# When the right sides of the HGRN2 levels are made: one level ahead of long VectorE work

## The chip, the cores and the metric

The kernel runs on one core of one Trainium2 chip. The metric is device time in microseconds (us), the median of several executions. Engines are named TensorE (PE in the profile, PEld for its weight loads), VectorE (DVE), ScalarE (ACT), GpSimd (POOL) and SyncE (SP). Each engine takes its instructions in the order in which they were issued to it, and an instruction that waits for a semaphore holds up all behind it on that engine.

## The reference, cut to what matters

The whole computation is a transformer of two blocks, 512 tokens wide 1024. The part that the change touches is the HGRN2 mixer of the second block: 8 heads of 128 features, a linear recurrence with a decay of its own for each feature and token, computed in chunks:

```python
bc = jnp.cumsum(gc, axis=2)                       # sums of the log forget gates
diff = bc[:, :, :, None, :] - bc[:, :, None, :, :]
decay = jnp.exp(jnp.where(mask[:, :, None], diff, NEG))
a = jnp.einsum('bhtd,bhsd,bhtsd->bhts', qc, kc, decay)
o = (jnp.einsum('bhtd,bhdv->bhtv', qc * jnp.exp(bc), s_st)
     + jnp.einsum('bhts,bhsv->bhtv', a, vc))
```

After it come a norm over each head, a gate, the output projection, and a mixture of experts (MoE).

## The kernel before

Everything of the mixer lies in one stage, `stage_h`. The features of a head are the 128 partitions, the 512 tokens the free axis, in four tiles of 128.

**Levels.** The matrix `a` inside a tile of 128 tokens cannot be one matrix product, since the decay depends on feature, source and target. It is split into 8 levels. Level 0 is the diagonal. At level `j` from 1 to 7 the tile is cut into blocks of `2**j` tokens, and only pairs with the source in the early half of a block and the target in the late half are made. With the decay taken against the last token of the early half it falls apart into a left side (k times a decay) and a right side (q times a decay), and one product of the two is all that level's pairs. Each level of each head passes through five steps:

- GpSimd subtracts the sum at the block's middle (`diff`, L2934), into one of four decay buffers. It first waits until the right side four levels before has been made (`q_ready`), because that one read the buffer.
- ScalarE takes the exponentials (`decays`, L2822 and L2823).
- GpSimd makes the left side (L2956), once TensorE has multiplied the level two before (two buffers). VectorE makes the right side (`times`, L3021), and counts `q_ready`.
- TensorE multiplies them (16 matmuls with 64 columns each, through the helper line L261) into one of two banks. For this it waits for both sides and for the bank.
- VectorE copies the level's pairs into the attention tile under a mask (`take`, L2999, and L3001 for level 0).

**Beside the levels.** TensorE also makes the projections of later heads, in pairs of blocks with seven products instead of eight; up to two products stand in front of each level (`H_BESIDE`). GpSimd makes their weight combinations (L443; L619 for the output projection that follows), ScalarE and VectorE put their parts together (L468, L499). Behind level 3 TensorE multiplies the values of the previous head. Directly behind level 5 it makes the six products between different tiles of 128 tokens (`products`), for which it waits for four VectorE instructions (L3074, L3075, L3076, L3078; the semaphore is `cross_in`).

**VectorE's order.** All of this is an order written out by hand. In a head from 2 to 6, before the change, it is:

- `j` = 3: `times(3)`, `take(2)`, additions of the pair (L499), then `sums` of the next head (an addition L2989, a running sum L2990, a copy L2992), then half of `finish` of the head two before (L3013, L3014)
- `j` = 4: `times(4)`, `take(3)`, the other half of `finish`, then the four instructions of `cross_in`
- `j` = 5: `times(5)`, `take(4)`, `take_values` (L3006, the previous head's result out of its bank)
- `j` = 6 and 7: `times`, `take`, additions; then `forget` of a later head

`sums` and `finish` start only in head 1 and head 2. In the last head, 7, there is no `sums`; `finish` of head 5 stands at `j` = 1 and 2, and at `j` = 3 and 5 stand sums for the output projection (`quads.sum_first`, L623, and `quads.sum_chunk`, L631 to L633). The first two products of that projection, which TensorE makes ahead of level 4 of the last head, need both halves of that `finish`.

In head 6 the last gate block but one is projected with 32 matmuls of 512 columns between levels 4 and 5, in head 7 the last one between levels 1 and 2. On ScalarE's queue of head 6 the square of the previous head's result (L723) stands in front of the reading of that gate block (L2779) and of the exponentials of level 1 of head 7. The square waits for `take_values`.

Of the kernel before, what the change touches and what calls it, by code (L numbers as in the profile page):

```python
# [20 lines left out]
HEADS = 8  # L21
# [91 lines left out]
def rows(i, n):  # L113
    return slice(i * n, (i + 1) * n)
# [715 lines left out]
def give(eng, ins, sem, count, by=1):  # L830

    ins.then_inc(sem, by)
    eng.wait_ge(sem, count)
# [1751 lines left out]
def stage_h(m):  # L2585
# [58 lines left out]
    with nc.Block() as block:  # L2644
# [330 lines left out]
        def _(dve):  # L2975
            step = m.vlink.on(dve)

            def forget(h):
                dve.wait_ge(m.evac, out_of("f", h))
                k, f, lo = k_of(h), b_of(h), lo_of(h)  # L2980
                step(nc.vector.tensor_scalar(k, k, oml[:, h:h + 1], None, ALU.mult))
                step(nc.vector.tensor_scalar(f, f, oml[:, h:h + 1], lb[:, h:h + 1], ALU.mult, ALU.add))
                step(nc.vector.tensor_scalar(lo, f, F_FLOOR, LN_EDGE, ALU.max, ALU.min))
                give(dve, nc.vector.tensor_scalar(f, f, LN_EDGE, None, ALU.max), log_in, h + 1)

            def sums(h):
                dve.wait_ge(log_out, h + 1)
                f = b_of(h)
                step(nc.vector.tensor_tensor(f, f, lo_of(h), ALU.add))  # L2989
                step(nc.vector.tensor_tensor_scan(out=W[:, 10, :], data0=m.c("restart"), data1=f, initial=0.0,  # L2990
                                                  op0=ALU.mult, op1=ALU.add))
                give(dve, nc.vector.tensor_copy(f, W[:, 10, :]), b_ready, h + 1)  # L2992

            def take(h, j):
                n = h * LEVELS + j
                dve.wait_ge(level_done, n + 1)
                mask, got = m.lvl[:, j:j + 1, :].broadcast_to([P, ST, P]), ps[:, 2 + n % 2, :]
                if j:
                    last = nc.vector.copy_predicated(late4(atts[h % 2], j), late4(mask, j), dense4(got, j))  # L2999
                else:  # L3000
                    last = nc.vector.copy_predicated(atts[h % 2], mask, tile4(got))  # L3001
                give(dve, last, level_out, n + 1)

            def take_values(h):
                dve.wait_ge(head_done, h + 1)
                give(dve, nc.vector.tensor_copy(A[:, h, :], ps[:, 6, :]), m.norm_in, norms[h].in_k)  # L3006

            def finish(h, i):
                half = rows(i, S // 2)
                y, std = A[:, h, half], norms[h].std[:, half]  # L3010
                dve.wait_ge(m.norm_std, norms[h].k)
                dve.wait_ge(m.evac, out_of("g", h))
                step(nc.vector.scalar_tensor_tensor(y, y, m.p("h_norm", h), std, ALU.mult, ALU.mult))  # L3013
                give(dve, nc.vector.tensor_tensor(y, y, g_of(h)[:, half], ALU.mult), head_out, 2 * h + i + 1)  # L3014

            def times(h, j):
                n = h * 7 + j
                dve.wait_ge(e_ready, n)
                if j == 1:
                    dve.wait_ge(m.evac, out_of("q", h))  # L3020
                give(dve, nc.vector.tensor_tensor(dense(H[:, 2 + n % 2, :], j), late(q_of(h), j), late(decay(n), j),  # L3021
                                                  ALU.mult), q_ready, n)

            def add(h, j):
                which = {P2: C11, P5: C22, P4: C21}
                for n, i in beside(h, j):
                    if i + 1 in which:
                        pairs.add(dve, n, which[i + 1], tiles(n))
# [16 lines left out]
            inputs(S4)  # L3045
            sums(0)
            forget(1)
            for h in range(HEADS):
                q, k = q_of(h), k_of(h)
                times(h, 1)  # L3050
                if h == 0:
                    sums(1)
                else:
                    take(h - 1, LEVELS - 1)
                step(nc.vector.memset(atts[h % 2], 0.0))
                take(h, 0)
                finishes = 1 if h == HEADS - 1 else 3
                for j in range(1, LEVELS):
                    if j > 1:
                        times(h, j)  # L3060
                        take(h, j - 1)
                        add(h, j - 1)
                    if 0 < h < HEADS - 1 and j == 3:
                        sums(h + 1)
                    if h > 1 and finishes <= j <= finishes + 1:
                        finish(h - 2, j - finishes)
                    if h == HEADS - 1 and j == 3:
                        dve.wait_ge(m.blocks_done, pairs.blocks_no(pairs.n - 1))
                        quads.sum_first(dve)
                    if h == HEADS - 1 and j == 5:  # L3070
                        quads.sum_chunk(dve, 0)
                    if j == 4:
                        dve.wait_ge(edge_in, h + 1)
                        step(nc.vector.tensor_tensor(q1[:, P:], q[:, P:], eq[:, P:], ALU.mult))  # L3074
                        step(nc.vector.tensor_tensor(k1[:, 0:3 * P], k[:, 0:3 * P], ek[:, 0:3 * P], ALU.mult))  # L3075
                        step(nc.vector.tensor_scalar(ek[:, rows(3, P)], q1[:, rows(3, P)], eq[:, 3 * P - 1:3 * P],  # L3076
                                                     None, ALU.mult))
                        give(dve, nc.vector.tensor_scalar(k0, k1[:, 0:P], eq[:, 2 * P - 1:2 * P], None, ALU.mult),  # L3078
                             cross_in, h + 1)
                    if h and j == VALUES + 2:  # L3080
                        take_values(h - 1)
                    if h + 2 < HEADS and j == 7:
                        forget(h + 2)
# [769 lines left out]
```

## Time and profile before

| what | value |
|---|---|
| median of 3 runs | 1935.07 us (1929.24 to 1937.03) |
| profiled execution, its own time | 1934.42 us |
| span of the profile, first to last instruction | 1932.5 us |
| TensorE busy | 1893.2 us, 98% of the span |
| VectorE, ScalarE, GpSimd busy | 47%, 30%, 38% |
| mean granted TensorE clock | 0.994 of full speed |

A timeline row gives the start, the duration, the engine, the line of the kernel, the operation, what it writes and reads, and how many instructions were merged into the row. Brackets at its end hold the time for which the engine stood idle before it and what is taken to have ended that; "issue" means that the profile names no cause. Starts are us from the start of the span. The heads run from about 1027 to 1290 us.

### The profile page before, as it was taken

The numbers are of one execution on the slowest core, as the hardware profiler recorded it, in microseconds if no ns is written. First come the engines' busy times: TensorE is split into PE (matmuls) and PEld (weight loads), VectorE is DVE, ScalarE is ACT, GpSimd is POOL, SyncE is SP. The second block draws the span as 40 slices with busy tenths as digits, with TensorE's granted clock in tenths as the row PEclk, the third lists the DMA queues.
The fourth block names the chain that finished last, engine by engine and source line by source line (L and its number), as shares of the span: only waits on it lengthen the run. The fifth ranks groups of instructions, "written<-read, shape, count | busy, mean of one in ns | idle before, by whom it ended". The sixth has DMA issues, their size and how long they took to land. (4 is left out here: it accounts for less than half of the span.)

```text
span 1932.5 us, 36862 instructions
## 1 busy us (share of the span) xinstructions
PE 1893.2 (98%) x15078; PEld 1629.3 (84%) x15078; DVE 912.4 (47%) x1225; ACT 578.6 (30%) x1234; POOL 727.9 (38%) x624
## 2 busy tenths in 40 slices
PE   9999999999999999999999999999999999999997
PEld 8778745888887888888877887778999999999996
DVE  3898687677565455444436777765100000000023
ACT  1443213455533111110036657543120211111102
POOL 5755522565544434444526777651300000000011
PEclk9999999999999999999999999999999999999999
DMA  9213750222215666631212111201957578778893
GB/s 332 91 55 142 266 206 25 81 98 88 83 44 198 212 205 214 217 121 60 103 66 67 67 56 61 74 13 70 322 207 248 197 233 276 256 262 334 336 348 155
DMA packets 82824, 313.58 MB, mean 162 GB/s; under 512 B 10121, under 2 KB 10641, under 8 KB 82529
## 3 DMA queue, kind: packets, MB, share of 16 engines
q1 hardware_dynamic: 75952, 289.73, 42.5%
q0 software_dynamic: 4464, 14.35, 2.1%
q10 hardware_dynamic: 2241, 7.14, 1.0%
q8 instruction: 122, 2.00, 0.4%
q14 instruction: 45, 0.37, 0.1%
HBM read 301.43 MB, written 9.75 MB: 161 GB/s over the span
## 5 line engine op out<-in xcount | busy, mean ns | idle before, releaser
L261 PE MATMUL banks<-sb_act,sb_ring 128*64 128x112 f32 (+9 forms) x5088 | 620.9, 300 | 1.2 <-ACT sb_ring L468 0.7
L261 PEld LDWEIGHTS banks<-sb_act,sb_ring 128*128 128x128 f32 (+1 forms) x5088 | 592.4, 174 | 23.2 <-issue 4.5
L261 PE MATMUL banks<-sb_x_norm,sb_ring 128*128 128x256 f32 (+3 forms) x1616 | 330.9, 403 | 3.4 <-ACT sb_ring L468 2.3
L261 PEld LDWEIGHTS banks<-sb_x_norm,sb_ring 128*128 128x128 f32 (+1 forms) x1616 | 242.4, 171 | 66.3 <-issue 29.6
L3730 DVE TENSOR_TENSOR sb_act<-sb_work,banks 128x192 f32<-128x192 f32 (+7 forms) x88 | 27.2, 309 | 482.7 <-PE banks L261 475.4
L443 POOL TENSOR_TENSOR sb_ring<-sb_ring 128x512 f32<-128x512 f32 x146 | 206.7, 1415 | 104.2 <-PE banks L261 53.7
L261 PE MATMUL banks<-sb_work,sb_ring 128*64 128x256 f32 (+2 forms) x1124 | 231.6, 407 | 3.2 <-ACT sb_ring L468 2.1
L261 PEld LDWEIGHTS banks<-sb_work,sb_ring 128*128 128x128 f32 (+1 forms) x1124 | 155.9, 165 | 56.9 <-issue 34.6
L3261 POOL DMA_INDIRECT sb_work<-first_expert_rows,sb_table x8 | 7.5, 939 | 442.9 <-DMA first_expert_rows<-sb_x_norm 440.8
L3532 ACT ACTIVATE sb_work<-banks 128x192 f32<-128x192 f32 (+7 forms) x88 | 25.8, 294 | 295.2 <-PE banks L261 293.2
L2370 ACT ACTIVATE sb_work<-banks 128x256 f32<-128x256 f32 x84 | 32.3, 384 | 216.8 <-PE banks L261 216.8
L499 POOL TENSOR_TENSOR sb_act<-sb_act,sb_ring 128x256 f32<-128x256 f32 x75 | 71.3, 951 | 66.8 <-ACT sb_act L468 59.2
L261 PEld LDWEIGHTS banks<-sb_ring,sb_act 128*128 128x128 f32 (+2 forms) x1136 | 89.5, 155 | 5.0 <-issue 4.8
L261 PE MATMUL banks<-sb_ring,sb_act 128*128 128x128 f32 (+2 forms) x1136 | 92.0, 274 | 0.3 <-DVE sb_act L3730 0.3
L261 PE MATMUL banks<-sb_x_res,sb_ring 128*128 128x256 f32 (+2 forms) x362 | 90.7, 405 | 0.8 <-PEq L2265 0.5
L261 PE MATMUL banks<-sb_work 128*128 128x256 f32 (+1 forms) x528 | 91.5, 340 | 0.0
L857 DVE SCALAR_TENSOR_TENSOR sb_act<-sb_act,sb_cond 128x1024 f32<-128x1024 f32 x63 | 84.3, 1338 | 6.4 <-DMA sb_act<-in_cond_w 3.7
L261 PEld LDWEIGHTS banks<-sb_act 128*64 128x64 f32 (+1 forms) x1176 | 69.7, 143 | 20.5 <-issue 12.3
L261 PE MATMUL banks<-sb_act 128*64 128x64 f32 (+3 forms) x1176 | 76.7, 248 | 9.6 <-issue 8.7
L261 PEld LDWEIGHTS banks<-sb_work 128*128 128x128 f32 (+1 forms) x528 | 74.4, 171 | 8.7
L2414 POOL TENSOR_TENSOR sb_work<-sb_ring 128x512 f32<-128x512 f32 x21 | 26.6, 1268 | 142.5 <-PE banks L261 138.2
L261 PEld LDWEIGHTS banks<-sb_x_res,sb_ring 128*128 128x128 f32 (+1 forms) x362 | 66.2, 187 | 16.3 <-issue 8.1
(530 smaller groups left out, 2589.2 us busy)
## 6 DMA issues: line engine op xcount, KB each, us to landing
sb_ring<-in_w_moe_up SPq DMA_DIRECT2D x176, 512.0 KB, 4.7
sb_ring<-in_w_moe_down SPq DMA_DIRECT2D x64, 704.0 KB, 6.5
sb_act<-in_cond_w SPq DMA_DIRECT2D x84, 512.0 KB, 3.7
sb_ring<-in_w_ffn_up SPq DMA_DIRECT2D x44, 512.0 KB, 5.1
sb_ring<-in_w_h_in SPq DMA_DIRECT2D x32, 512.0 KB, 4.3
sb_ring<-in_w_in SPq DMA_DIRECT2D x28, 512.0 KB, 6.2
sb_ring<-in_w_m_in SPq DMA_DIRECT2D x24, 512.0 KB, 4.0
sb_ring<-in_w_ffn_down SPq DMA_DIRECT2D x16, 704.0 KB, 5.4
```

The costliest lines, as they stand in the source:

```text
L261: last = m.nc.tensor.matmul(out[part], weights[:, part], act, start=start, stop=stop, skip_group_check=skip)
L443: made = lambda a, b, out: give(pool, m.nc.gpsimd.tensor_tensor(out, a, b, ALU.subtract), m.combined, self.weights_no(j, which))
L499: made = lambda out, x, y: give(eng, engine.tensor_tensor(self.halves(out), x, y, ALU.add), m.added, self.added_no(j, which))
L857: step(m.nc.vector.scalar_tensor_tensor(out, src, w, out, ALU.mult, ALU.add))
L2370: nc.scalar.activation(part, bank(j, i), ACT.Copy).then_inc(partials, 1)
L2414: made = lambda a, b, out, n: give(pool, nc.gpsimd.tensor_tensor(out, a, b, ALU.subtract), combined, weights_no(j, n))
L3261: nc.gpsimd.indirect_dma_start(got[2 * t + j], None, table, bass.IndirectOffsetOnAxis(ap=m.table[:, c:c + 1], axis=0)).then_inc(got_sem[2 ...
L3532: nc.scalar.activation(silu_t[j % 2][:, 0:cap], ps[:, 2 * j % BANKS, 0:cap], ACT.Silu).then_inc(silu, 1)
L3730: nc.vector.tensor_tensor(hid[:, j, 0:cap], silu_t[j % 2][:, 0:cap], ps[:, (2 * j + 1) % BANKS, 0:cap], ALU.mult).then_inc(m.evac, 2)
```

## The change

The right sides of levels 4 and 5 in heads 1 to 6, and of levels 2 to 5 in head 7, are made one step of the loop earlier: after `take` and the additions of step `j`, and ahead of the other work of that step, instead of at the start of step `j + 1`. In heads 2 to 6 VectorE's order becomes `times(3)`, `take(2)`, additions, `times(4)`, `sums`, half of `finish`, `take(3)`, `times(5)`, the other half of `finish`, the four of `cross_in`, `take(4)`, `take_values`. Head 0 stays as it was. No instruction is added or removed, and no other queue's order is touched.

```diff
--- before.py
+++ after.py
@@ -3045,6 +3045,7 @@
             inputs(S4)
             sums(0)
             forget(1)
+            ahead_of = lambda h: () if h == 0 else (3, 4) if h < HEADS - 1 else (1, 2, 3, 4)
             for h in range(HEADS):
                 q, k = q_of(h), k_of(h)
                 times(h, 1)
@@ -3057,9 +3058,12 @@
                 finishes = 1 if h == HEADS - 1 else 3
                 for j in range(1, LEVELS):
                     if j > 1:
-                        times(h, j)
+                        if j - 1 not in ahead_of(h):
+                            times(h, j)
                         take(h, j - 1)
                         add(h, j - 1)
+                    if j in ahead_of(h):
+                        times(h, j + 1)
                     if 0 < h < HEADS - 1 and j == 3:
                         sums(h + 1)
                     if h > 1 and finishes <= j <= finishes + 1:
```

## Rows read from the trace of the kernel before

**Rows 1.** The page's part 1, busy time of each engine over the whole span.

```profile
PE 1893.2 (98%) x15078; PEld 1629.3 (84%) x15078; DVE 912.4 (47%) x1225; ACT 578.6 (30%) x1234; POOL 727.9 (38%) x624
```

**Rows 2.** Timeline of TensorE in head 2: start, duration, engine, line, operation.

```profile
1108.15 0.66 PE L261 MATMUL banks<-sb_act 128*64 128x64 f32 x16
...
1110.76 1.93 PE L261 MATMUL banks<-sb_x_norm,sb_ring 128*64 128x256 f32 x16
1113.41 0.69 PE L261 MATMUL banks<-sb_act 128*64 128x64 f32 x16 [0.72 <-issue]
1113.90 1.51 PE L261 MATMUL banks<-sb_work 128*64 128x128 f32 x24
```

**Rows 3.** Timeline of VectorE in head 2, same columns.

```profile
1102.32 0.96 DVE L2989 TENSOR_TENSOR sb_act<-sb_act,sb_work 128x512 f32<-128x512 f32 x1
1103.32 2.18 DVE L2990 TENSOR_TENSOR_SCAN sb_work<-sb_cst,sb_act 128x512 f32<-128x512 f32 x1
1105.53 0.78 DVE L2992 COPY sb_act<-sb_work 128x512 f32<-128x512 f32 x1
1106.34 0.48 DVE L3013 SCALAR_TENSOR_TENSOR sb_act<-sb_act,sb_par 128x256 f32<-128x256 f32 x1
...
1107.32 0.42 DVE L3021 TENSOR_TENSOR sb_act<-sb_act,sb_more 128x256 f32<-128x256 f32 x1
1107.78 0.44 DVE L2999 COPY_PREDICATED sb_work<-sb_lvl,banks 128x256 f32<-128x256 uint32 x1
1108.25 0.95 DVE L3013 SCALAR_TENSOR_TENSOR sb_act<-sb_act,sb_par 128x256 f32<-128x256 f32 x1
1109.23 1.38 DVE L3014 TENSOR_TENSOR sb_act<-sb_act 128x256 f32<-128x256 f32 x1
1110.64 0.97 DVE L3074 TENSOR_TENSOR sb_work<-sb_act,sb_work 128x384 f32<-128x384 f32 x1
1111.65 0.56 DVE L3075 TENSOR_TENSOR sb_work<-sb_act,sb_work 128x384 f32<-128x384 f32 x1
...
1112.56 0.29 DVE L3078 TENSOR_SCALAR sb_work<-sb_work 128x128 f32<-128x128 f32 x1
1112.88 0.43 DVE L3021 TENSOR_TENSOR sb_act<-sb_act,sb_more 128x256 f32<-128x256 f32 x1
```

**Rows 4.** Timeline of GpSimd (POOL) in head 2, same columns.

```profile
1101.49 1.24 POOL L2934 TENSOR_TENSOR sb_act<-sb_act 128x512 f32<-128x512 f32 x1
1102.81 1.60 POOL L443 TENSOR_TENSOR sb_ring<-sb_ring 128x512 f32<-128x512 f32 x1
1104.49 1.53 POOL L2956 TENSOR_TENSOR sb_act<-sb_act,sb_more 128x256 f32<-128x256 f32 x1
1107.88 1.04 POOL L2934 TENSOR_TENSOR sb_more<-sb_act 128x512 f32<-128x512 f32 x1 [1.86 <-DVE sb_act L3021]
1108.99 1.33 POOL L443 TENSOR_TENSOR sb_ring<-sb_ring 128x512 f32<-128x512 f32 x1
1110.41 0.79 POOL L2956 TENSOR_TENSOR sb_act<-sb_act 128x256 f32<-128x256 f32 x1
1113.45 1.04 POOL L2934 TENSOR_TENSOR sb_more<-sb_act 128x512 f32<-128x512 f32 x1 [2.26 <-DVE sb_act L3021]
```

**Rows 5.** Timeline of TensorE, the three longest idle times in heads 6 and 7.

```profile
1245.60 0.69 PE L261 MATMUL banks<-sb_act 128*64 128x64 f32 x16 [2.94 <-issue]
...
1258.50 0.69 PE L261 MATMUL banks<-sb_act 128*64 128x64 f32 x16 [0.90 <-POOL sb_act L2956]
...
1269.43 0.69 PE L261 MATMUL banks<-sb_act 128*64 128x64 f32 x16 [2.91 <-issue]
```

**Rows 6.** Timeline of ScalarE, in head 6.

```profile
1252.36 0.63 ACT L723 ACTIVATE sb_act<-sb_act 128x512 f32<-128x512 f32 x1 [7.19 <-DVE sb_act L3006]
```

**Rows 7.** Timeline of all engines in head 7, two rows.

```profile
1275.98 0.29 DVE L3078 TENSOR_SCALAR sb_work<-sb_work 128x128 f32<-128x128 f32 x1
...
1278.21 1.51 PE L261 MATMUL banks<-sb_work 128*64 128x128 f32 x24
```

## The prediction

> **What bounds the kernel now.** I read the page's busy times first, then TensorE's idle times in the stage of the heads, then VectorE and GpSimd side by side in one head.
>
> TensorE is busy for 98% of the span [rows 1], so this change can only move what TensorE waits for. Between two levels of a head it has other products to do, and a late right side is mostly hidden. The list of its idle times shows where it is not. In head 2 it is through with the products ahead of level 5 at 1112.69 (1110.76 + 1.93), but starts the level at 1113.41, 0.72 later [rows 2], 0.10 after VectorE ended the right side of level 5 (1112.88 + 0.43 = 1113.31) [rows 3]. The same place in heads 3, 4 and 5 has the same idle time, so there are four. In head 6, where nothing stands between the values of head 5 and level 4, it idles for 2.94, in head 7 ahead of level 3 for 2.91, and ahead of level 1 of head 7 for 0.90, there behind GpSimd's left side [rows 5]. The whole reach of the change is therefore 4 × 0.72 + 2.94 + 2.91 = 8.7 us, 0.45% of the time.
>
> VectorE has no pause in head 2 from 1102.32 to 1113.31 [rows 3]; it is what sets these ends. GpSimd does pause there: 1.86 ahead of its subtraction at 1107.88 and 2.26 ahead of the one at 1113.45, both for a right side (L3021) [rows 4].
>
> **How the two engines meet.** VectorE's instructions with operands in SBUF are long where GpSimd is at work. L3013 takes 0.48 at 1106.34, in GpSimd's pause, and 0.95 at 1108.25: it ends at 1109.20, 0.28 behind the subtraction's end (1107.88 + 1.04 = 1108.92) [rows 3, 4]. L3014 ends at 1110.61, 0.29 behind L443 (1110.32). It goes both ways: L443, issued at 1102.81, ends 1.13 behind L2989's end, the running sum 1.09 behind L443, the left side 0.52 behind the running sum, the copy 0.29 behind the left side. Two ready queues so take turns, and each VectorE instruction pays for one of GpSimd. The mask copy, which reads a bank, takes its 0.44 beside a subtraction [rows 3, 4]. From the same rows: L2989 ends 0.55 behind its predecessor on the other side, L3074 0.41, the left side of level 6 0.59.
>
> The Trainium skill, page "SBUF — State Buffer", section "Who interferes with whom", says that the two engines share a pair of ports under an exclusive lock, that a VectorE instruction with two SBUF inputs is blocked by a GpSimd instruction that reads SBUF, and that order of issue decides who blocks. By that rule the pauses of GpSimd are what gives VectorE its short instructions, and the trace agrees (0.48 against 0.95). Without it, on unblocked durations, the change would gain in heads 2 to 5; with it, it loses there, as the turns below do.
>
> **The change part by part.** No instruction is added, so VectorE does the same set ahead of `take_values` as before. Moving `times(5)` ahead of `cross_in` only exchanges one thing that TensorE waits for with the next: the six products stand directly behind level 5, which takes 0.49 from start to start (1113.41 to 1113.90) [rows 2]. `cross_in` is there at 1112.85 before (1112.56 + 0.29) and gets 0.46 of `times(5)` in front. What else happens to it depends on GpSimd, whose two pauses end when the right sides come earlier.
>
> Heads 2 to 5, in head 2's times. I carry on the turns, each end being the other engine's last end plus the remainder above (0.28 for a right side or half of `finish`; 0.90 for a subtraction, an estimate: 1.04 less the 0.14 by which 0.42 exceeds 0.28). From 1102.32:
> `times(4)` waits for the subtraction that ends at 1102.73 and ends at 1103.01; L443 1104.14; L2989 1104.69; left side of level 5 1105.21; running sum 1106.30; now the subtraction that used to pause, 1107.20; copy 1107.49; L443 1108.62; L3013 1108.90; L3014 1109.35 unblocked, since the left side of level 6 waits for level 4's products (1108.15 + 0.66); left side 1109.94; mask copy 1109.82; `times(5)` 1110.22; L3013 1110.74, ahead of the next subtraction, which waits for `times(5)`; that subtraction 1111.64; L3014 1111.93; L443 1113.06; L3074 1113.47; L3075 1114.06; the left side of level 7, free when level 5 is done, 1114.65; L3076 and L3078, 0.29 and a start each, about 1115.10.
> So `cross_in` comes at 1115.10 instead of 1112.85, 2.25 later: 0.46 for `times(5)`, and about 1.8 for a subtraction, an L443 and a left side that GpSimd used to do later. The six products start 0.10 behind it, 1115.20 against 1113.90: level 5 loses its idle time of 0.72, and 2.02 stand one step later. Cost 1.30 a head, 5.2 in four. Bounds: without turns 1112.85 + 0.46 + 0.10 = 1113.41, a gain of 0.49 a head; if the left side of level 7 goes ahead of L3075, 1115.36 and a cost of 1.56. I take 1.30, as every remainder is a row. Head 1 has no `finish` in front: I take nothing, with up to 0.3 either way, hidden by the products ahead of its level 5.
>
> Head 6. `times(4)` no longer stands behind `sums` and `finish`, so the 2.94 go. But ScalarE's square of head 5 waits 7.19 for `take_values` [rows 6], and the reading of the gate block and the exponentials of level 1 of head 7 are queued behind it. `take_values` has the same VectorE work in front as before, plus the turns. In head 2's sum these are 2.25 less the 0.46 that only changed sides, 1.8; the stretch of head 6 has L619 in place of L443, and GpSimd is never held by products, so up to 2.3. I take 2.0. Level 1 of head 7, late already by 0.90 [rows 5], then starts 2.0 later than before, and the 2.94 have moved there. Bounds: 0 (no turns) to 2.3.
>
> Head 7. `times(2)` goes into VectorE's wait for the norm of head 5, and `times(3)` ahead of the second half of `finish`; the idle time of 2.91 at level 3 [rows 5] shrinks to some 0.3, as `times(3)` ends 2.56 earlier by the same turns. Then the six products are next: they start at 1278.21, `cross_in` is there at 1276.27 (1275.98 + 0.29) [rows 7]. Ahead of it now stand all the instructions that stood there, less `times(2)`, plus `times(5)`, so it comes at about the old time, 1276.0 to 1276.5, and the products at about 1276.3. The gain is 1278.21 − 1276.3 = 1.9; bounds 0.5 (turns as dear as in head 2) and 2.91.
>
> **The sum:** 5.2 + 2.0 − 1.9 = 5.3 us slower. I take it that nothing behind the heads takes it up (TensorE is busy for 98% [rows 1]), so: 1934.42 + 5.3 = 1939.7 for the profiled execution's own time. The median of the runs shown lies 0.65 above that, so 1940.4.
>
> **Rivals.**
> *It does what it is written for (faster).* GpSimd's earlier work fits beside the mask copies and bank reads, and VectorE is not delayed. Then 4 × 0.49 in heads 2 to 5, nothing in head 6 (the square still waits for the same `take_values`), and 2.91 in head 7: 4.9 faster, 1930.2. For it: the idle times are plainly VectorE's. Against: the rows show no SBUF instruction of VectorE that stayed short beside a GpSimd one issued first. It decides where `cross_in` moves by less than 0.95 (0.72 + 0.23, where the gap given up equals the one won: 1113.90 − 0.10 − 1112.85).
> *A wash.* Only the first released subtraction falls on VectorE, the second and its L443 come behind `cross_in`: 0.46 + 0.9, cost 0.3 to 0.4 a head. 4 × 0.4 + 1.0 − 1.9 = +0.7, 1935.8. For it: by the turns the second subtraction is released at 1110.2, only 2.6 ahead of the old `cross_in`.
> *Dearer.* The left side of level 7 goes first (1.56 a head), head 6 costs 2.3, and head 7's `cross_in` is late as well (gain 0.5): +8.0, 1943.1. For it: the tie is within 0.1 us.
>
> **How the numbers follow.** Forecast 0.60, faster 0.22, wash 0.12, dearer 0.06. The range goes from the faster rival, 1930.2, to one microsecond past the dearer one, 1944; the forecast's own range is 1937 to 1943. A measurement here tells about 0.5%, 9.7 us, from no change. No case reaches that; with the scatter of the runs (1929 to 1937 for one kernel) I give 0.10 to slower, from the forecast's and the dearer case's upper ends, 0.04 to faster, and 0.86 to the same.
>
> **What would show it.** Right: in heads 2 to 5 no idle time ahead of level 5, and about 2 ahead of the six products behind it; GpSimd's pauses of 1.86 and 2.26 gone and L3013, L3014 and L3074 of the first half long (0.8 to 1.4); in head 6 no 2.94 ahead of level 4 and some 2.9 ahead of level 1 of head 7; in head 7 at most 0.5 ahead of level 3, and a new short one ahead of its six products. Wrong: `cross_in` within 0.95 of its old place behind level 4, or an idle time ahead of level 1 of head 7 that stays under 1.

## The result, and the profile after

The changed kernel takes 1945.34 us in the median of 8 runs (1940.22 to 1946.83), the kernel before 1933.88 on the same chip (8 runs, 1929.24 to 1937.03). The ratio is 1.0056, with an interval from 1.0048 to 1.0065: 11.5 us slower. The forecast was 1940.4, a loss of 5.3 on the profiled execution, and the median lies 1.3 above the end of its range. The profiled executions differ alike: spans of 1943.8 and 1932.5, own times of 1945.63 and 1934.42. Of all runs reported here one, of the kernel with only head 7 changed, took 3742.76 us at a mean clock of 0.841 and is left out of its ratio.

The page's busy times of the changed kernel answer to [rows 1]:

```profile
PE 1899.5 (98%) x15078; PEld 1620.1 (83%) x15078; DVE 920.1 (47%) x1225; ACT 578.0 (30%) x1234; POOL 722.8 (37%) x624
```

The number of instructions is the same on every engine, but TensorE is busy for 6.3 us longer. Waiting alone cannot do that; some of its instructions have become longer. That is the first sign of what the prediction left out.

TensorE in head 2 of the changed kernel, against [rows 2]. Level 5 is the row at 1112.67, the six products the row at 1115.42:

```profile
1110.95 1.93 PE L261 MATMUL banks<-sb_x_norm,sb_ring 128*64 128x256 f32 x16
1112.67 0.66 PE L261 MATMUL banks<-sb_act 128*64 128x64 f32 x16
1115.42 1.53 PE L261 MATMUL banks<-sb_work 128*64 128x128 f32 x24 [2.08 <-DVE sb_work L3082]
```

Level 5 starts at once, and the idle time of 0.72 is gone. One step later stands a new one of 2.08, ended by the last instruction of `cross_in` (L3074, L3075, L3076 and L3078 of before are L3078, L3079, L3080 and L3082 now). VectorE of the same stretch, against [rows 3]:

```profile
1106.57 0.43 DVE L2992 COPY sb_act<-sb_work 128x512 f32<-128x512 f32 x1
1107.04 0.48 DVE L3013 SCALAR_TENSOR_TENSOR sb_act<-sb_act,sb_par 128x256 f32<-128x256 f32 x1
1107.56 1.15 DVE L3014 TENSOR_TENSOR sb_act<-sb_act 128x256 f32<-128x256 f32 x1
...
1109.20 0.91 DVE L3021 TENSOR_TENSOR sb_act<-sb_act,sb_more 128x256 f32<-128x256 f32 x1
1110.15 0.83 DVE L3013 SCALAR_TENSOR_TENSOR sb_act<-sb_act,sb_par 128x256 f32<-128x256 f32 x1
1111.02 1.15 DVE L3014 TENSOR_TENSOR sb_act<-sb_act 128x256 f32<-128x256 f32 x1
1112.20 1.52 DVE L3078 TENSOR_TENSOR sb_work<-sb_act,sb_work 128x384 f32<-128x384 f32 x1
1113.76 0.96 DVE L3079 TENSOR_TENSOR sb_work<-sb_act,sb_work 128x384 f32<-128x384 f32 x1
...
1115.08 0.29 DVE L3082 TENSOR_SCALAR sb_work<-sb_work 128x128 f32<-128x128 f32 x1
```

GpSimd beside it, against [rows 4]:

```profile
1107.17 1.25 POOL L2934 TENSOR_TENSOR sb_more<-sb_act 128x512 f32<-128x512 f32 x1 [1.71 <-DVE sb_act L2992]
1108.50 1.34 POOL L443 TENSOR_TENSOR sb_ring<-sb_ring 128x512 f32<-128x512 f32 x1
1109.91 0.79 POOL L2956 TENSOR_TENSOR sb_act<-sb_act 128x256 f32<-128x256 f32 x1
1110.78 1.10 POOL L2934 TENSOR_TENSOR sb_more<-sb_act 128x512 f32<-128x512 f32 x1
1111.96 1.34 POOL L443 TENSOR_TENSOR sb_ring<-sb_ring 128x512 f32<-128x512 f32 x1
1113.51 0.80 POOL L2956 TENSOR_TENSOR sb_act<-sb_act 128x256 f32<-128x256 f32 x1 [0.20 <-PE banks L261]
```

The subtraction at 1110.78 paused for 2.26 before and stood behind `cross_in`; now it comes without a pause, and it, the L443 and the left side behind it stand beside the four instructions that TensorE waits for next. L3078 and L3079, unblocked 0.56 each, take 1.52 and 0.96. `cross_in` is there at 1115.37; the prediction had it at 1115.10.

TensorE in heads 3 to 7, against [rows 5]. The rows at 1270.98 and 1279.53 are levels 1 and 3 of head 7, the others the six products:

```profile
1151.71 2.36 PE L261 MATMUL banks<-sb_work 128*64 128x128 f32 x24 [2.05 <-DVE sb_work L3082]
...
1188.83 1.95 PE L261 MATMUL banks<-sb_work 128*64 128x128 f32 x24 [2.08 <-DVE sb_work L3082]
...
1226.53 2.10 PE L261 MATMUL banks<-sb_work 128*64 128x128 f32 x24 [2.05 <-DVE sb_work L3082]
...
1263.63 1.69 PE L261 MATMUL banks<-sb_work 128*64 128x128 f32 x24 [2.30 <-DVE sb_work L3082]
...
1270.98 0.69 PE L261 MATMUL banks<-sb_act 128*64 128x64 f32 x16 [1.37 <-POOL sb_act L2956]
...
1279.53 0.69 PE L261 MATMUL banks<-sb_act 128*64 128x64 f32 x16 [0.53 <-issue]
...
1290.41 1.53 PE L261 MATMUL banks<-sb_work 128*64 128x128 f32 x24 [1.90 <-DVE sb_work L3082]
```

The 2.94 of head 6 are gone, the 2.91 of head 7 are 0.53, and every head from 2 to 7 has a new idle time of about 2 ahead of its six products. But look at the duration of the products themselves: 1.53 in head 2, and 2.36, 1.95, 2.10 and 1.69 in heads 3 to 6, for the same 24 instructions of the profile. The windows behind head 2's and head 3's products say why. The columns are the stretch, its length, the busy time of PE, PEld, DVE, ACT and POOL, then the granted TensorE clock, the DMA share and GB/s:

```profile
1115.40:1117.00 1.60, 1.58 (x27) 1.51 (x29) 1.53 (x3) 0.00 (x0) 0.00 (x0) 1.00 0.00 0
...
1151.70:1153.00 1.30, 1.29 (x16) 1.29 (x18) 1.23 (x3) 0.00 (x0) 0.00 (x0) 0.70 0.06 13
1153.00:1155.00 2.00, 2.00 (x23) 2.00 (x22) 1.67 (x4) 0.00 (x0) 1.47 (x2) 0.50 0.00 0
1155.00:1157.00 2.00, 2.00 (x34) 2.00 (x32) 0.00 (x0) 0.24 (x1) 1.08 (x2) 0.84 0.00 0
```

Behind the idle time of head 2 the granted clock stays at 1.00; behind that of head 3 it falls to 0.50, which is 1.2 of 2.4 GHz, while TensorE has no idle time at all. The distances between two heads' products show the price: from head 3 to head 4 it is 37.12 (1188.83 − 1151.71), from head 4 to head 5 37.70. The run with only heads 1 to 6 changed (below), which has no fall behind these heads, has 35.45 and 36.02 there. A fall costs 1.67 or 1.68.

Where the 11.3 us of the profiled execution went, in the place of the six products against before: 0.15 is there by head 1 already; 1.37, 1.37, 3.02 and 3.04 come in heads 2 to 5, of which 1.67 and 1.68 are falls behind heads 3 and 4; 3.53 come up to level 1 of head 7 (1270.98 against 1258.50), of which one more fall, behind head 5, takes 1.66; head 7 gives back 0.28, and the rest of the kernel 0.9. The fall behind head 6 costs nothing, since TensorE waits for level 1 of head 7 anyway: from head 6's products to that level it is 7.35 here, and 7.34 in a run without that fall (the one filled with 8 matmuls, below).

### The profile page after: what moved, and what is told of

Same layout as the page of the kernel before. It is cut to its first block and busy times, and to the rows that moved or that the text cites. A ratio compares the mean times of both kernels' runs of the same rounds, so it can differ in the third digit from the quotient of the medians.

```text
span 1943.8 us, 36862 instructions
## 1 busy us (share of the span) xinstructions
PE 1899.5 (98%) x15078; PEld 1620.1 (83%) x15078; DVE 920.1 (47%) x1225; ACT 578.0 (30%) x1234; POOL 722.8 (37%) x624
## 5 line engine op out<-in xcount | busy, mean ns | idle before, releaser
L443 POOL TENSOR_TENSOR sb_ring<-sb_ring 128x512 f32<-128x512 f32 x146 | 203.9, 1397 | 107.1 <-PE banks L261 56.8
L261 PEld LDWEIGHTS banks<-sb_work,sb_ring 128*128 128x128 f32 (+1 forms) x1124 | 152.0, 166 | 62.0 <-issue 35.8
L261 PE MATMUL banks<-sb_work 128*128 128x256 f32 (+1 forms) x528 | 93.6, 352 | 12.5 <-DVE sb_work L3082 12.5
```

Of the source, the lines that this page charges most:

```text
L261: last = m.nc.tensor.matmul(out[part], weights[:, part], act, start=start, stop=stop, skip_group_check=skip)
L443: made = lambda a, b, out: give(pool, m.nc.gpsimd.tensor_tensor(out, a, b, ALU.subtract), m.combined, self.weights_no(j, which))
```

## The experiments

All were timed against the kernel before on the same chip. Lines in some of them are shifted by 2 to 4 by inserted lines.

**Only heads 1 to 6, only head 7.**

```diff
-ahead_of = lambda h: () if h == 0 else (3, 4) if h < HEADS - 1 else (1, 2, 3, 4)
+ahead_of = lambda h: () if h in (0, HEADS - 1) else (3, 4)
```

> The change in heads 1 to 6 alone; head 7 keeps its old order. Theory (turns with GpSimd make cross_in late in heads 2 to 6, the granted clock falls behind the new idle times, head 7 gives nearly nothing back): nearly all of the 11.3 us stays, 9 to 12 us slower than before, with an idle time of about 2.0 ahead of the six products in heads 2 to 5 and 2.9 ahead of level 3 of head 7. Rival (the last head, where four right sides move, costs most of it): 0 to 4 us slower.

```diff
-ahead_of = lambda h: () if h == 0 else (3, 4) if h < HEADS - 1 else (1, 2, 3, 4)
+ahead_of = lambda h: () if h < HEADS - 1 else (1, 2, 3, 4)
```

> The change in head 7 alone. Theory: the idle time of 2.91 at level 3 shrinks to 0.5 or less and about 1.9 of it stands again ahead of the six products of head 7, so the time is 0 to 1.5 us under that of before. The forecast's step for head 7 (1.9 us won) would show as 1.9 us. Rival (the last head costs most of the loss): 6 us or more slower.

The first took 1943.21 us, ratio 1.0057 [1.0043, 1.0071]; the second 1933.4, ratio 0.9997 [0.9988, 1.0006]. The loss comes from heads 1 to 6, and head 7's part wins nothing that shows in the median. In head 7 alone the 2.91 ahead of level 3 became 0.51, as forecast, and 1.90 stood anew ahead of the six products: level 1 to products took 19.42 us, 19.71 before. In the first run the products of heads 2 to 5 stood 1.36 a head later than before, once the place of head 1 is taken off, with no fall of the clock behind heads 2 to 4 and one each behind heads 5 and 6. So the 1.36 are there without any fall, and the falls are not the same in each execution.

**TensorE kept busy in the new idle time.** The changed kernel with matmuls ahead of the six products whose result nobody reads: 14, then 8.

```diff
                     if j == BETWEEN:
+                        if 1 < h < HEADS - 1:
+                            keep_busy(m, 4, 14)
                         products(h)
```

> The changed kernel with 14 matmuls of ones by ones (128 columns, into a part of a bank that the six products overwrite) between level 5 and the wait for cross_in in heads 2 to 6, so that TensorE does not idle there; cross_in comes when it came. Nothing else is touched. Theory (the idle time lets the granted clock fall to half for some 3.5 us, 1.7 us lost each time, in heads 3, 4 and 5 on the path): the granted clock stays at full speed through the heads, and the time is 5 us under that of the changed kernel, 5 to 7 us over before, with runs closer together than its 1940 to 1947. Rival (the clock falls whatever TensorE does there, or the 14 matmuls end behind cross_in): 10 to 12 us over before.

> The filled kernel again with 8 matmuls of ones by ones instead of 14: those 14 took 3.39 us and ended about 1.2 us behind cross_in in every head, so 8 should take 1.94 and end ahead of it. Theory (the idle time ahead of the six products is what lets the granted clock fall): no fall inside the heads up to level 1 of head 7, the six products start 1.3 to 1.4 later a head than before as in the changed kernel without a fall, and the time is 6 to 8 us over before, with runs within 3 us. Rival (the fall has another cause): falls behind some of the six products, 9 to 12 us over before.

With 14 it took 1942.8 us, 1.0046 [1.0032, 1.006], 8.9 above before and so between theory and rival. The filling ran for 3.39 and the products started some 1.2 behind `cross_in` in each head, so it cost about what it saved; no fall stood behind the products. With 8 it took 1940.38, 1.0035 [1.0022, 1.0049], 6.4 above before. TensorE in head 2 of that kernel (the row of L268 is the filling; the profile counts 16 for the 8 matmuls):

```profile
1111.66 2.05 PE L268 MATMUL banks<-sb_ones 128*128 128x128 f32 x16
1113.81 1.53 PE L261 MATMUL banks<-sb_work 128*64 128x128 f32 x24
```

The products wait for `cross_in` as long as before, TensorE has work meanwhile, and the granted clock is 1.00 behind all of them. The products of heads 1 and 6 are 178.65 apart: 5.04 more than before. That is four times 1.36, less the 0.39 that head 6 gives (35.45 from head 5's products to its own, 35.84 before). So the falls go when the idle time is filled, with `cross_in` as late as ever; the profile of each filled kernel is of one execution.

**Once more, unaltered.** Two more profiled executions of the changed kernel.

> The changed kernel once more, unaltered, for a second profiled execution. Theory (its executions differ by how many of the new idle times are followed by a fall of the granted clock, 1.7 us each where it lies on the path): its span is 1938.7 us plus 1.7 for each fall behind the six products of heads 2 to 5, within 1 us; the first profiled execution had three and 1943.8. Rival (the two sets of times come from elsewhere, as from the stage's end or the mixture of experts): the six products of heads 3 to 5 stand where they stood in the first, and the difference lies behind 1300 us.

> The changed kernel a third time, unaltered, with the same expectations: theory, a span of 1938.7 us plus 1.7 for each fall of the granted clock behind the six products of heads 2 to 5, within 1 us; rival, the six products of heads 3 to 5 at the places of the first profiled execution whatever the span is.

They took 1938.70 and 1942.37 us, before 1932.44 beside them; their spans are 1936.8 and 1940.5. The spans missed what the theory had given them, 1940.4 and 1945.5, by 3.6 and 5.0: they reached head 1's products earlier by 1.8 and 2.6 than the first execution (as runs of any of these kernels do, 1077.3 to 1080.2), head 7 took 1.15 less from its level 1 to its products, and what stands behind those products 0.6 and 1.2 less. But the places inside the heads follow the falls. The products of heads 2 to 5 in the execution with one fall, then in that with four:

```profile
1113.60 1.53 PE L261 MATMUL banks<-sb_work 128*64 128x128 f32 x24 [2.08 <-DVE sb_work L3082]
...
1149.88 1.84 PE L261 MATMUL banks<-sb_work 128*64 128x128 f32 x24 [2.04 <-DVE sb_work L3082]
...
1186.98 1.53 PE L261 MATMUL banks<-sb_work 128*64 128x128 f32 x24 [2.06 <-DVE sb_work L3082]
...
1223.00 1.53 PE L261 MATMUL banks<-sb_work 128*64 128x128 f32 x24 [2.05 <-DVE sb_work L3082]
```

```profile
1112.81 1.63 PE L261 MATMUL banks<-sb_work 128*64 128x128 f32 x24 [2.08 <-DVE sb_work L3082]
...
1150.79 2.04 PE L261 MATMUL banks<-sb_work 128*64 128x128 f32 x24 [2.05 <-DVE sb_work L3082]
...
1187.92 1.64 PE L261 MATMUL banks<-sb_work 128*64 128x128 f32 x24 [2.08 <-DVE sb_work L3082]
...
1225.61 1.78 PE L261 MATMUL banks<-sb_work 128*64 128x128 f32 x24 [2.04 <-DVE sb_work L3082]
```

A duration over 1.53 marks a fall here. The idle times are the same to 0.04 in both. From head 1's products to head 6's:

| execution | falls behind heads 2 to 5 | us | over before |
|---|---|---|---|
| before | 0 | 173.61 | |
| changed, filled with 8 | 0 | 178.65 | 5.04 |
| changed, second | 1 | 180.28 | 6.67 |
| only heads 1 to 6 | 1 | 180.32 | 6.71 |
| changed, first | 3 | 183.67 | 10.06 |
| changed, third | 4 | 185.36 | 11.75 |

Each fall adds 1.63 to 1.70. The rival, that the products stand in the same places whatever the span is, is out.

**Which right side sets the subtraction free.**

```diff
-ahead_of = lambda h: () if h == 0 else (3, 4) if h < HEADS - 1 else (1, 2, 3, 4)
+ahead_of = lambda h: () if h in (0, HEADS - 1) else (3,)
```

> Only the right side of level 4 is moved, in heads 1 to 6. Theory (it is the right side of level 5, made ahead of cross_in, that lets GpSimd's subtraction, weight combination and left side in; the subtraction that waits in the same stretch of before is held by the sums' copy anyway): the six products start within 0.3 of before in each head, no fall of the clock behind them, 0 to 3 us under before. Rival (the forecast's turns: the first subtraction, set free by the right side of level 4, costs about 0.9 a head): 3 us or more over before.

The same line with `(4,)` in place of `(3,)`:

> Only the right side of level 5 in heads 1 to 6 is made early; level 4 and all of head 7 stay as before. Theory (the loss hangs on the subtraction that times(5) sets free, whose L443 and left side then stand ahead of the first instructions of cross_in): the six products of heads 2 to 5 come about 1.3 us a head later, as in the run with both levels, and the time is 6 to 10 us above the kernel before. Rival (both early right sides are needed to bring the subtraction and the L443 ahead of cross_in): less than 0.6 a head, at most 3 us above the kernel before.

Level 4 alone: 1932.19 us, 0.9993 [0.9984, 1.0002], no loss. Its idle time ahead of level 5 stays at about 0.5, and GpSimd pauses ahead of the second subtraction for 2.71. Level 5 alone: 1944.93, 1.0069 [1.0055, 1.0083], 12.5 above before and more than either theory had. GpSimd in head 2 of that kernel:

```profile
1105.82 1.04 POOL L2934 TENSOR_TENSOR sb_more<-sb_act 128x512 f32<-128x512 f32 x1 [1.85 <-DVE sb_act L3021]
...
1109.22 1.10 POOL L2934 TENSOR_TENSOR sb_more<-sb_act 128x512 f32<-128x512 f32 x1
1110.40 1.46 POOL L443 TENSOR_TENSOR sb_ring<-sb_ring 128x512 f32<-128x512 f32 x1
```

The first pause is there as in [rows 4], the second is gone. The products of heads 2 to 5 come 1.49 later per head, besides a fall behind head 2 (2.60 for the products, clock 0.50). So the right side of level 5 alone makes the loss, through the subtraction behind it. The 6 to 10 expected lacked more than one thing: from head 1's products to those of head 7 the profile has 11.0 more than before, 6.0 of it in the four heads, 1.6 at level 1 of head 7, which waits 2.18 for GpSimd's left side, and 3.3 in two falls, the second one behind the 2.90 ahead of level 3 of head 7.

**GpSimd held until `cross_in` is made.** The changed kernel, with one wait in front of GpSimd's left side of level 6 in heads 2 to 6; then the same wait in the kernel before.

```diff
                     n = h * 7 + j
+                    if j == 6 and 1 < h < HEADS - 1:
+                        pool.wait_ge(cross_in, h + 1)
                     pool.wait_ge(e_ready, n)
```

> The changed kernel with one wait more on GpSimd: in heads 2 to 6 it makes the left side of level 6, and all behind it, only after cross_in. VectorE's order is that of the changed kernel. Theory (the delay of cross_in is GpSimd's left side, subtraction and weight combination that take turns with VectorE): VectorE's second half of finish and the first two instructions of cross_in take 0.42 to 0.56 again, cross_in comes about 2.3 us earlier than in the changed kernel, TensorE has no idle time of over 0.3 at level 5 or at the six products, the clock does not fall, and the time is 3 to 7 us under before. Rival (VectorE's new order alone makes cross_in late): within 2 us of the changed kernel, 9 to 12 us over before. Second rival (the held GpSimd makes levels 6 and 7 late): idle time ahead of level 6 or 7.

> The kernel before with the wait for cross_in on GpSimd alone, no right side moved. Theory (the early right side and the held GpSimd each remove one of two waits; without the early one TensorE still waits for the right side of level 5 behind cross_in): the 0.7 ahead of level 5 shrinks to about 0.3 in heads 2 to 5, the 2.94 ahead of level 4 of head 6 stays, and the time is 0 to 2.5 us under before. Rival (GpSimd alone is what costs, the place of the right sides is nothing): 5 us or more under before, like the held kernel.

With the change it took 1928.07 us, 0.9974 [0.9965, 0.9983]: 5.9 under before, 17 under the change alone. The wait alone took 1933.58, 1.0000 [0.9991, 1.0009]. VectorE in head 2 of the held kernel:

```profile
1108.39 0.48 DVE L3015 SCALAR_TENSOR_TENSOR sb_act<-sb_act,sb_par 128x256 f32<-128x256 f32 x1
1108.91 0.42 DVE L3016 TENSOR_TENSOR sb_act<-sb_act 128x256 f32<-128x256 f32 x1
1109.37 0.56 DVE L3080 TENSOR_TENSOR sb_work<-sb_act,sb_work 128x384 f32<-128x384 f32 x1
1109.96 0.56 DVE L3081 TENSOR_TENSOR sb_work<-sb_act,sb_work 128x384 f32<-128x384 f32 x1
```

The same four took 0.83, 1.15, 1.52 and 0.96 above. GpSimd now pauses for 3.22 ahead of its left side, the idle times ahead of level 5 and of the six products are both gone in heads 2 to 5, and the products of heads 1 and 6 are 167.03 apart. The second rival shows in head 6 alone, with idle times of 0.78 and 0.50 ahead of levels 6 and 7. This is the turn-taking of the prediction, taken away at the one place where it counts. The Trainium skill, page "SBUF — State Buffer", section "Who interferes with whom", says that the order of issue decides which of the two engines is blocked; the trace agrees, as each of the four is at its short duration as soon as GpSimd has issued nothing ahead of it.

**Held for longer, and head 7's sum moved.** The held kernel with `sum_first` of head 7 moved behind its `cross_in`; the first of the two runs also holds GpSimd earlier in head 6.

```diff
                         dve.wait_ge(m.blocks_done, pairs.blocks_no(pairs.n - 1))
-                        quads.sum_first(dve)
...
                              cross_in, h + 1)
+                        if h == HEADS - 1:
+                            quads.sum_first(dve)
```

```diff
+                    if h == HEADS - 2 and j == 5:
+                        pool.wait_ge(cross_in, h + 1)
```

> The held kernel with two steps more: in head 6 GpSimd waits for cross_in already behind the left side of level 5, and in head 7 VectorE makes sum_first behind cross_in instead of ahead of it. Theory (VectorE's work ahead of cross_in and take_values sets TensorE's last waits): the idle time ahead of level 1 of head 7 falls from 1.9 to 1 or less, the one of 1.9 ahead of the six products of head 7 goes and about 0.8 of it stands again one product later, and the time is 1 to 3 us under the held kernel, 7 to 9 under before. Rival (these waits are set by ScalarE and by GpSimd's left sides): within 0.5 of the held kernel.

> The changed kernel with GpSimd held in heads 2 to 6 until the four of cross_in are made, at the point of the fourth head run unchanged, and sum_first of head 7 moved behind its cross_in; the earlier hold in head 6 of the sixth run is left out. Theory (moving sum_first is worth about 2.3 us by itself, the earlier hold took it back): level 1 of head 7 to the six products takes 17.0 to 17.4 us, the 1.90 of idle time ahead of them is gone, and the time is 1.5 to 2.5 us under that of the fourth run, 7.5 to 8.5 us under the kernel before. Rival (what sum_first gives is lost again behind the products, where level 6 or the first products of the output projection wait for it): the same time as the fourth run, 5 to 6 us under the kernel before.

With both it took 1928.15 us, 0.997 [0.9958, 0.9982], nothing under the held kernel. The move gave 2.27 in head 7 (level 1 to products 17.16 against 19.43); the earlier hold took 1.69 of it back between head 6's products and level 1 of head 7 (9.49 against 7.80), where three left sides come late. TensorE in heads 6 and 7; the idle times of 1.09, 1.95 and 1.84 are 0.78, 0.50 and 1.89 in the held kernel:

```profile
1249.35 0.69 PE L261 MATMUL banks<-sb_act 128*64 128x64 f32 x16 [1.09 <-POOL sb_act L2958]
...
1252.84 1.56 PE L261 MATMUL banks<-sb_act 128*64 128x64 f32 x32 [1.95 <-POOL sb_act L2958]
...
1256.24 0.69 PE L261 MATMUL banks<-sb_act 128*64 128x64 f32 x16 [1.84 <-POOL sb_act L2958]
```

GpSimd had paused for 6.38. With the move alone: 1925.99 us, 0.9966 [0.9952, 0.998]; 6.4 under the kernel before beside it, where 7.5 to 8.5 had been expected. Level 1 to products took 17.33 (expected 17.0 to 17.4). It has the lowest median here, 2.1 under the held kernel's, but the two were timed on different chips, and the intervals of their ratios overlap: that it is faster is not shown by the times.

## Why the prediction was wrong, step by step

**The cost in heads 2 to 5 (1.30 a head): right in mechanism and size.** 1.36 measured, and `cross_in` 0.27 from its forecast place. One link in the chain was wrong: the forecast let the first subtraction run ahead of the sums' copy, set free by `times(4)`. It is level 1 of the next head, reads those sums, and in the changed kernel waits for the copy (1107.17, 1.71 of pause left). Its turn only moved to L3014 behind. What makes the loss is the release by `times(5)`, as the two runs with one level show.

**The idle time was priced as idle time only: the step that failed.** The forecast put 2.02 of idle time behind level 5 for 0.72 ahead of it, and took the matmuls behind as long as before; a price for the clock stands neither in its sum nor in a rival. In the first profiled execution the granted clock fell to 0.50 behind the products of heads 3, 4 and 5, for 1.7 each: 5.0 of the 6.0 us that the forecast of 5.3 lacks against 11.3. Nothing in the heads of the profile of before showed it. These are its windows behind its own idle times of 2.94 and 2.91 [rows 5], with the granted clock at 1.00:

```profile
1245.60:1250.00 4.40, 4.40 (x36) 2.08 (x38) 4.23 (x6) 0.00 (x0) 3.16 (x3) 1.00 0.00 0
...
1269.00:1273.00 4.00, 3.57 (x66) 3.43 (x68) 3.90 (x4) 2.00 (x5) 3.42 (x4) 1.00 0.02 4
```

Outside the heads it did have a granted clock of 0.50 with TensorE at work, from 308 to 312 and from 1334 to 1340. The 8 runs agree with falls that come and go: three took 1940.2 to 1942.3 with a mean clock of 0.995, five 1945.0 to 1946.8 with 0.992 or 0.993. The mean clock is no count of the falls in the heads, as the others enter it too: the profile of before has none there and 0.994.

**Head 6 (2.0): right in size and in the wait, not in the place.** The 2.94 ahead of level 4 vanished, but they did not all move to level 1 of head 7, where some 2.9 had been forecast: 2.30 stand ahead of head 6's own products, which the forecast did not have, and 1.37 at that level in the first execution (2.61 and 2.62 in the other two). From head 5's products to that level it is 42.79 (1264.35 − 1221.56) without a fall, in the run filled with 8, and 40.92 before (1258.50 − 1217.58): 1.87. The square waited 9.05 for `take_values`, 7.19 before:

```profile
1264.87 0.63 ACT L723 ACTIVATE sb_act<-sb_act 128x512 f32<-128x512 f32 x1 [9.05 <-DVE sb_act L3006]
```

**Head 7 (−1.9): the second step that missed.** "It comes at about the old time" was said of `cross_in`. It came 19.37 behind level 1, 17.77 before, and the gain was 0.28. VectorE in head 7 of the changed kernel, against [rows 7]:

```profile
1282.98 2.18 DVE L623 TENSOR_TENSOR sb_work<-sb_act 128x1024 f32<-128x1024 f32 x1
...
1288.27 0.75 DVE L3080 TENSOR_SCALAR sb_work<-sb_work 128x128 f32<-128x128 f32 x1
1289.05 1.30 DVE L3082 TENSOR_SCALAR sb_work<-sb_work 128x128 f32<-128x128 f32 x1
```

The sum took 1.46 before, the last two 0.29 each: they meet a left side and an L619 that the earlier levels set free. The forecast's bound of 0.5 was the nearer one. The second and third executions of the same kernel show the other case: level 1 to products is 18.29 and 18.28 there. In both the gate block's matmuls took 8.76 instead of 7.07, the left side was issued behind L3082 (in the second at 1283.94 and 1283.71), and the last two took 0.29 each. So head 7's gain hangs on which of the two engines issues first, and a slower TensorE can even help there.

**The rivals.** The faster one fell with the turns, and the wash with the 1.36. The dearer one came nearest in size, 1943.1, by luck: of its three terms only the gain of 0.5 in head 7 came near (0.28), the heads cost 1.36 and not 1.56, and the falls are not in it.

**What stays open.** When the clock falls. The same idle time of 2.04 to 2.08 was followed by a fall in 8 of 12 cases in the three executions, and the places differ. The Trainium skill, page "TensorE: Matmul & The Clock Gate", section "What's actually happening", says that the number of matmuls that one kernel makes at the low clock at its start differs between runs. No run here was read for its start; what differs here is which idle times a fall follows (3, 1 and 4 falls in the three executions).

## What to carry to other kernels

An instruction moved earlier also sets free what waits for it on the other engine, and that work then runs against the next thing on the path; where a wait can keep it back until the urgent instructions are made, the same change turned from 11.5 us slower into 5.9 faster. A new idle time of TensorE of about 2 us is to be priced as its length plus a possible fall of the granted clock (here up to 1.7 us each), in a range and not as one number. Profile a kernel more than once before a difference of a few us is put down to a place.

## What the runs showed of the hardware

Falls of the granted clock behind idle times of 2.04 to 2.08 us, but none behind 2.94 and 2.91 in the profile of before, were not expected. The kernel before probably meets them as well in some of its executions, though no profile of it shows one. In the runs with only head 7 changed and with the wait alone, head 6 is that of before, with its idle time of 2.94 ahead of level 4, and the gate block behind it took 8.76 instead of 7.07. TensorE of the kernel with the wait alone, and its window there:

```profile
1244.32 0.69 PE L261 MATMUL banks<-sb_act 128*64 128x64 f32 x16 [2.94 <-issue]
1244.81 8.76 PE L261 MATMUL banks<-sb_x_norm,sb_ring 128*64 128x512 f32 x32
```

```profile
1246.00:1248.00 2.00, 2.00 (x6) 0.60 (x4) 1.93 (x3) 0.00 (x0) 0.80 (x1) 0.50 0.00 0
```

That is also why the wait alone showed no gain in its profile: heads 2 to 5 came 0.42 earlier each (from 34.09 to 33.67 between the products of heads 1 and 2), and this fall took the 1.7 back. A second one, ahead of level 3 of head 7, cost 1.3 (21.01 from level 1 to the products, 19.71 before). It began while TensorE still stood idle: the granted clock is 0.92 from 1268 to 1269 and 0.50 from there on, and the level starts at 1269.54.
